# Row tiles loaded first, the input norm's stages in another order, and the 64-row tile of four projections as plain fp32 on two column tiles

**Profiler page.** The page is one execution under the profiler, slowest core; times in us unless marked ns, Lnnn a source line. Parts: engine busy times, 40 slices in busy tenths (PEclk is TensorE's granted clock), DMA queues, the critical chain, the costliest instruction groups (busy, mean ns, idle before and its releaser), DMA issues.

```text
span 946.8 us, 15593 instructions
## 1 busy us (share of the span) xinstructions
PE 902.6 (95%) x6373; PEld 563.4 (60%) x6373; DVE 393.8 (42%) x680; ACT 278.3 (29%) x352; POOL 59.0 (6%) x64
## 2 busy tenths in 40 slices
PE   7999999899999999989999999999999999989795
PEld 5998777688999888754443444443444344433351
DVE  7478789678998655573111100111010121101005
ACT  2344023454423752153122221222221222122020
POOL 1000000000000000043010000000000000000000
PEclk8999999999999999979999999999999999999997
DMA  9445123224333435935999999999999999999942
GB/s 341 176 140 152 66 97 133 96 83 134 134 127 110 140 128 201 423 131 147 418 418 420 420 420 421 420 421 422 422 420 422 421 421 421 421 421 422 411 163 69
DMA packets 40157, 264.43 MB, mean 279 GB/s; under 512 B 6386, under 2 KB 6642, under 8 KB 9264
## 3 DMA queue, kind: packets, MB, share of 16 engines
q1 hardware_dynamic: 35840, 254.25, 67.5%
q0 software_dynamic: 3984, 7.46, 2.2%
q10 hardware_dynamic: 288, 2.10, 0.5%
HBM read 258.51 MB, written 11.04 MB: 285 GB/s over the span
## 4 chain that ended last, share of the span: by engine, by line
PE 77%; DMA 17%; DVE 4%; ACT 1%; issue 1%; SPq 0%; ACTq 0%; DVEq 0%
PE ps L1416 18%; DMA raw_x<-wstream 16%; PE ps L1436 7%; PE ps L1154 7%; PE ps L1156 7%; PE ps L1155 7%; PE ps L1393 5%; PE ps L1363 5%; PE ps L1180 3%; PE ps L1179 3%; PE ps L1181 3%; PE ps L1204 2%; PE ps L1222 2%; PE ps L1422 1%; DVE rows_sb L745 1%; DMA ln_in_gb<-ln_in 1%
## 5 line engine op out<-in xcount | busy, mean ns | idle before, releaser
L1416 PE MATMUL ps<-raw_x,xs 128*64 128x512 f32 x1024 | 235.6, 602 | 17.4 <-DMA raw_x<-wstream 17.3
L1416 PEld LDWEIGHTS ps<-raw_x,xs 128*64 128x64 f32 x1024 | 71.0, 137 | 134.8 <-issue 132.5
L1436 PE MATMUL ps<-raw_x,actT 128*64 128x512 f32 x512 | 115.4, 593 | 0.0
L479 ACT ACTIVATE w_hi<-raw_dense 128x2048 fp32r<-128x2048 f32 x41 | 78.3, 1910 | 99.2 <-PE ps L1181 62.0
L705 DVE TENSOR_TENSOR w_lo<-raw_dense,w_hi 128x2048 fp32r<-128x2048 f32 x41 | 93.8, 2287 | 32.2 <-ACT w_hi L479 32.1
L810 DVE SCALAR_TENSOR_TENSOR cT_sb<-uT_sb,conv_par,cT_sb 128x350 f32<-128x350 f32 x210 | 106.0, 573 | 0.6
L1154 PE MATMUL ps<-hT_hi,w_hi 128*128 128x320 f32 x320 | 100.4, 314 | 0.2 <-issue 0.2
L1156 PE MATMUL ps<-hT_hi,w_lo 128*128 128x320 f32 x320 | 99.0, 309 | 0.0
L1155 PE MATMUL ps<-hT_lo,w_hi 128*128 128x320 f32 x320 | 99.0, 309 | 0.0
L965 DVE TENSOR_TENSOR onehot<-iota_r,rankm 128x192 bf16<-128x192 f32 x33 | 11.8, 358 | 175.4 <-PE ps L1393 175.3
L1393 PEld LDWEIGHTS ps<-onehot,h1b 128*128 128x128 bf16 x2304 | 69.1, 98 | 25.7 <-issue 25.7
(11 more groups left out here) (248 smaller groups left out, 1058.8 us busy)
## 6 DMA issues: line engine op xcount, KB each, us to landing
raw_x<-wstream SPq DMA_DIRECT2D x192, 1024.0 KB, 22.1
raw_dense<-wstream SPq DMA_DIRECT2D x43, 1024.0 KB, 4.8
ln_gb<-ln POOLq DMA_DIRECT2D x2, 1024.0 KB, 7.2
raw_dense<-wstream ACTq DMA_DIRECT2D x2, 1024.0 KB, 12.6
y_gathered<-y_tok SPq DMA_DIRECT2D x2, 1024.0 KB, 7.1
const<-consts SPq DMA_DIRECT2D x1, 1297.5 KB, 15.5
rows_sb<-x SPq DMA_DIRECT2D x2, 512.0 KB, 3.8
ln_in_gb<-ln_in SPq DMA_DIRECT2D x1, 1024.0 KB, 9.3
```

The lines of the kernel that those rows point to most:

```text
L479: go(whi[:, i % 2, :], raw_d[:, i % RAW_D, :], ACT.Copy).then_inc(ss("hi_ready"), 1)
L1416: i = mm(ps[64 * h:64 * h + 64, 1 + odd, :], x, w[h][:, k, :], start=half == 0 and k == 0, stop=half == 1 and k == 3)
L1436: i = mm(ps[64 * h:64 * h + 64, 4 + par, :], a, w[:, f, h, :], start=j == 0 and f == 0, stop=j == 1 and f == 1)
```

**Old kernel.**

| what | value |
|---|---|
| median of 3 runs | 949.81 us (948.92 to 949.93) |
| profiled execution | 948.58 us, span 946.8 us |
| TensorE busy | 902.6 us (95%) |
| TensorE weight loads | 563.4 us (60%) |
| VectorE busy | 393.8 us (42%) |
| ScalarE busy | 278.3 us (29%) |
| GpSimd busy | 59.0 us (6%) |
| HBM | 285 GB/s over the span |
| chain that ended last, by engine | PE 77%, DMA 17%, VectorE 4%, ScalarE 1% |

**Computes.**

```python
h = layer_norm(x, ln_in_g, ln_in_b)            # 256 + 64 rows of 1024
z = h @ w_in                                   # 1024 x 6144: q | k | v | g | glu | ga | gb
q, k = rotary(q, pos), rotary(k, pos) * DK ** -0.5
u = glu[..., :1024] * sigmoid(glu[..., 1024:])
# branch A: retention over q, k, v with 4 heads, group norm, * silu(g), @ w_ret_out
# branch B: depthwise conv of width 31 over u, layer norm, silu, @ w_conv_out
a = (sigmoid(ga) * y_ret + sigmoid(gb) * y_conv) @ w_out
h = layer_norm(ALPHA * h + a, ln1_g, ln1_b)
m = hier_moe(h)                                # 32 experts with FF = 512, two for each row
pe = (p @ w_ple_proj) * sigmoid(h @ w_ple_gate)
y = layer_norm(ALPHA * h + m + pe, ln2_g, ln2_b)
```

**Modification.** Five things change. All three row tiles of `x` are loaded before the norm's constants, and the input norm does the statistics of all tiles, then all normalizations, then all low parts, the low part of the first weight chunk last. The first wide chunk is written as three passes (high by high, low rows, low weights), each behind its own wait, and the filler matmuls that keep TensorE busy get other counts. In the row halves of Q, K, V and the output projection the 64-row tile multiplies in plain fp32 from the raw chunk, 256 channels on each half of the array's columns, in place of three fp32r products of 512 channels; GpSimd makes the fp32 rows for it (`hT_s`). The 64-row tile of the gate is split over two column tiles likewise. As the raw chunk is now read by TensorE, its slot is refilled on `pe_done` and no longer on `lo_ready`, and whatever reads the 64-row results (rotary, copy of V, merge, sigmoid) reads two halves of 64 partitions.

```diff
...
 TAP_GROUPS = ((1, 2), (3, 4), (5, 6, 7))
-WARM = (16, 6, 9, 3, 5, 0, 0, 0, 15, 5)
+WARM = (19, 3, 3, 1, 5, 0, 0, 0, 15, 5)
 GAMMA = [1.0 - 2.0 ** (-5.0 - h) for h in range(HEADS)]
...
     hT = [a.put("hT_hi", [128, KT, TOK], R), a.put("hT_lo", [128, KT, TOK], R)]
...
@@ -303,11 +304,18 @@
         b = (0, 2, 6)[t]
         return ps[0:ROWS[t], b:b + 2, :].rearrange("p b c -> p (b c)")
 
-    def rowsT_psum(t):
+    def rowsT_psum(t, sample_bank=0):
 
         if ROWS[t] == 64:
-            return ps[:, 0, :].rearrange("p (k c) -> p k c", k=KT)
+            return ps[:, sample_bank, :].rearrange("p (k c) -> p k c", k=KT)
         return ps[:, 4 + 2 * t:6 + 2 * t, :].rearrange("p b (k c) -> p (b k) c", k=KT // 2)
+
+    def split_columns(t, bank):
+
+
+        if ROWS[t] == 128:
+            return [(ps[:, bank, :], slice(0, 512))]
+        return [(ps[64 * h:64 * h + 64, bank, 0:256], slice(256 * h, 256 * h + 256)) for h in range(2)]
 
     def place_of(m, odd, j):
 
...
             sp.dma_start(rows[0:ROWS[t], t, :], x[128 * t:128 * t + ROWS[t], :]).then_inc(x_in[t], 16)
-            if t == 1:
+            if t == 2:
                 sp.dma_start(ln_in_gb[:], ln_in.unsqueeze(0).broadcast_to([128, 2, D_MODEL])).then_inc(ss("ln_in_in"), 16)
         sp.dma_start(const[:, 0:C_MASK], consts[:, 0:C_MASK]).then_inc(ss("ident_in"), 16)
...
@@ -341,22 +349,19 @@
                 sp.dma_start(triu[:], triangle).then_inc(ss("const_in"), 16)
         with sp.Fori(1, 10) as n:
             for i in range(RAW_D):
-                sp.wait_ge(ss("lo_ready"), n * RAW_D + (i - RAW_D + 1))
+                sp.wait_ge(ss("pe_done"), n * RAW_D + (i - RAW_D + 1))
                 sp.dma_start(raw_d[:, i, :], wstream[ds(n * RAW_D + i, 1)].rearrange("a p c -> (a p) c")).then_inc(raw_d_in[i], 16)
-        sp.wait_ge(ss("lo_ready"), 40 - RAW_D + 1)
+        sp.wait_ge(ss("pe_done"), 40 - RAW_D + 1)
         sp.dma_start(raw_d[:, 0, :], wstream[40]).then_inc(raw_d_in[0], 16)
 
         sp.wait_ge(ss("m_ready"), 4)
         for l in range(6):
             sp.dma_start(raw_x[l][:], wstream[DENSE + l + SWAP_FIRST[l]]).then_inc(raw_x_in[l], 16)
         for i in (GATE0, GATE0 + 1):
-            sp.wait_ge(ss("lo_ready"), i - RAW_D + 1)
+            sp.wait_ge(ss("pe_done"), i - RAW_D + 1)
             sp.dma_start(raw_d[:, i % RAW_D, :], wstream[i]).then_inc(raw_d_in[i % RAW_D], 16)
         for l in range(6, RING):
-            if l < 8:
-                sp.wait_ge(ss("lo_ready"), SPLIT - 1 + (l - 6))
-            else:
-                sp.wait_ge(ss("pe_done"), SPLIT - 1 + (l - 8) // 2)
+            sp.wait_ge(ss("pe_done"), SPLIT - 1 + (l - 6) // 3)
             sp.dma_start(raw_x[l][:], wstream[DENSE + l + SWAP_FIRST[l]]).then_inc(raw_x_in[l], 16)
 
         def fetch(r, b, swap=SWAP):
...
         pool.dma_start(b_route[:], route_b).then_inc(ss("route_in"), 16)
+        pool.wait_ge(ss("hT_lo"), TILES)
+        nc.gpsimd.tensor_tensor(hT_s[:], *(z[:, :, SEQ:TOK].bitcast(F) for z in hT), ALU.add).then_inc(ss("sample_ready"), 1)
         pool.wait_ge(ss("wide_free"), 2 + 8)
...
             act.wait_ge(ss("hT_psum"), t + 1)
-            go(hT[0][:, :, 128 * t:128 * t + ROWS[t]], rowsT_psum(t), ACT.Copy).then_inc(ss("hT_hi"), 1)
+            go(hT[0][:, :, 128 * t:128 * t + ROWS[t]], rowsT_psum(t, 2), ACT.Copy).then_inc(ss("hT_hi"), 1)
 
         for t in range(TILES):
             root(t)
-        hT_high(0)
         hi(0)
-        hT_high(1)
-        hT_high(2)
+        for t in range(TILES):
+            hT_high(t)
 
         def head_copies(h):
             act.wait_ge(ss("heads_T"), h + 1)
...
                 for t in range(TILES):
-                    go(vrow[0:ROWS[t], t, (b - 2) * 512:(b - 1) * 512], ps[0:ROWS[t], triple(b)[t], :], ACT.Copy).then_inc(ss("v_ready"), 1)
+                    for src, cols in split_columns(t, triple(b)[t]):
+                        m = go(vrow[0:ROWS[t], t, (b - 2) * 512:(b - 1) * 512][:, cols], src, ACT.Copy)
+                    m.then_inc(ss("v_ready"), 1)
             if 2 <= i <= 9:
                 if i == 2:
                     act.wait_ge(ss("conv_in"), 32)
...
         def merge_in(blk, t):
-            rr = rows[0:ROWS[t], t, 512 * blk:512 * blk + 512]
-            stt(out=rr, in0=rr, scalar=ALPHA, in1=ps[0:ROWS[t], triple(blk)[t], :], op0=ALU.mult, op1=ALU.add).then_inc(ss("out_evac"), 1)
+            for src, cols in split_columns(t, triple(blk)[t]):
+                rr = rows[0:ROWS[t], t, 512 * blk:512 * blk + 512][:, cols]
+                i = stt(out=rr, in0=rr, scalar=ALPHA, in1=src, op0=ALU.mult, op1=ALU.add)
+            i.then_inc(ss("out_evac"), 1)
 
         def merge_begin(t):
             if t < 2:
...
             cols = slice(128 * t, 128 * t + ROWS[t])
-            tt(hT[1][:, :, cols], rowsT_psum(t), hT[0][:, :, cols].bitcast(F), ALU.subtract).then_inc(ss("hT_lo"), 1)
-            if t == 0:
-                lo(0)
-
-        layer_norm(ln_in_gb, "ln_in_in", "h_rows", ln_tmp, x_begin, h_low)
+            tt(hT[1][:, :, cols], rowsT_psum(t, 2), hT[0][:, :, cols].bitcast(F), ALU.subtract).then_inc(ss("hT_lo"), 1)
+
+        for t in range(TILES):
+            x_begin(t)
+        dve.wait_ge(ss("ln_in_in"), 16)
+        for t in range(TILES):
+            dve.wait_ge(ss("root_out"), t + 1)
+            link(V.reciprocal(rstd[:, t:t + 1], rstd[:, t:t + 1]))
+            norm_tile(t, ln_in_gb, "h_rows", ln_tmp, rows[0:ROWS[t], t, :])
+        for t in range(TILES):
+            h_low(t)
+        lo(0)
         dve.wait_ge(ss("conv_in"), 32)
         dve.wait_ge(ss("const_in"), 32)
 
...
 
         def rotary(w, t):
-            q, bank = ROWS[t], triple(w)[t]
-            src = ps[0:q, bank, :].rearrange("p (h a d) -> p h a d", h=HEADS, a=2)
-            cos = const[0:q, C_COS + 64 * t:C_COS + 64 * t + 64]
-            sin = const[0:q, C_SIN + 64 * t:C_SIN + 64 * t + 64].unsqueeze(1).broadcast_to([q, HEADS, 64])
-            cos8 = cos.unsqueeze(1).broadcast_to([q, 2 * HEADS, 64])
-            A = rot[0:q, 0, :].rearrange("p (h a d) -> p h a d", h=HEADS, a=2)
-            Bv = rot[0:q, 1, :].rearrange("p (h a d) -> p h a d", h=HEADS, a=2)
-            out = qk[0:q, w, t, :].rearrange("p (h a d) -> p h a d", h=HEADS, a=2)
-            tt(rot[0:q, 0, :].rearrange("p (g d) -> p g d", d=64), ps[0:q, bank, :].rearrange("p (g d) -> p g d", d=64), cos8, ALU.mult).then_inc(ss("dve_step"), 1)
+            n, heads = (HEADS, 1) if ROWS[t] == 128 else (HEADS // 2, 2)
+            cols = n * DK
+            src8 = ps[:, triple(w)[t], 0:cols].rearrange("p (g d) -> p g d", d=64)
+            src = ps[:, triple(w)[t], 0:cols].rearrange("p (h a d) -> p h a d", h=n, a=2)
+            cos = const[:, C_COS + 64 * t:C_COS + 64 * t + 64]
+            sin = const[:, C_SIN + 64 * t:C_SIN + 64 * t + 64].unsqueeze(1).broadcast_to([128, n, 64])
+            A = rot[:, 0, 0:cols].rearrange("p (h a d) -> p h a d", h=n, a=2)
+            Bv = rot[:, 1, 0:cols].rearrange("p (h a d) -> p h a d", h=n, a=2)
+            tt(rot[:, 0, 0:cols].rearrange("p (g d) -> p g d", d=64), src8,
+               cos.unsqueeze(1).broadcast_to([128, 2 * n, 64]), ALU.mult).then_inc(ss("dve_step"), 1)
             tt(Bv[:, :, 0, :], src[:, :, 1, :], sin, ALU.mult).then_inc(ss("dve_step"), 1)
             link.n += 2
             tt(Bv[:, :, 1, :], src[:, :, 0, :], sin, ALU.mult).then_inc(ss("row_free"), 1)
             dve.wait_ge(ss("dve_step"), link.n)
             dve.wait_ge(ss("row_free"), 6 + TILES * w + t + 1)
-            tt(out[:, :, 0, :], A[:, :, 0, :], Bv[:, :, 0, :], ALU.subtract).then_inc(ss("qk_rows"), 1)
-            tt(out[:, :, 1, :], A[:, :, 1, :], Bv[:, :, 1, :], ALU.add).then_inc(ss("qk_rows"), 1)
+            q = ROWS[t]
+            for h in range(heads):
+                p = slice(64 * h, 64 * h + q)
+                out = qk[0:q, w, t, cols * h:cols * h + cols].rearrange("p (h a d) -> p h a d", h=n, a=2)
+                for a, op in ((0, ALU.subtract), (1, ALU.add)):
+                    last = h == heads - 1
+                    tt(out[:, :, a, :], A[p, :, a, :], Bv[p, :, a, :], op).then_inc(ss("qk_rows") if last else ss("dve_step"), 1)
+                    link.n += not last
+            dve.wait_ge(ss("dve_step"), link.n)
             dve.wait_ge(ss("qk_rows"), 2 * (TILES * w + t + 1))
 
         def head_scale(h):
...
             m.then_inc(ss("pe_done"), 1)
 
-        def row_half(c, par, src, banks, first, last, k0, tile_done=None):
+        def row_half(c, slot, par, src, sample, banks, first, last, k0, tile_done=None):
 
             pe.wait_ge(ss("lo_ready"), c + 1)
             w = [q[:, par, :].rearrange("p (k c) -> p k c", k=4) for q in (whi, wlo)]
             for t in range(TILES):
                 q = ROWS[t]
+                if q < 128:
+                    wr = raw_d[:, slot, :].rearrange("p (k c) -> p k c", k=4)
+                    for k in range(4):
```

(50 more changed lines are left out.)

**Estimate beforehand.** TensorE was taken to bound the kernel up to the experts, DMA among them. Gains of 5 us (start) and 8 (64-row tile), less 1.3 (VectorE, merge and copies), gave 11.7 us, so 938 us, range 931 to 944.

**Outcome.** The edit saved 1.1% of the run time.

The changed kernel takes 940.69 us (median of 5 runs, 935.02 to 941.18) against 949.81 us for the kernel before (5 runs, 948.82 to 950.57; its trace is of a separate execution of 948.58 us). The ratio is 0.9891 with a 95% interval of 0.9865 to 0.9916: 9.1 us faster, where 11.8 had been forecast. The execution that the profiler took is the 935.02 us one, the fastest of the five, with a span of 933.2 us against 946.8; its trace shows 13.6 us gained. The other four took 938.87 to 941.18 us. So there are two questions: where the 13.6 us come from, and what takes up to 6 us of them back in most executions.

The account below looks back on a forecast made before the run.

Parts of the forecast that it names:

- The feared outcome of 958 us: Row halves: column tiles don't overlap at 256 columns, each takes 3.8 us, not 2.7; slower by over 0.2%: 3% chance.
- The start: Before the first wide matmul: normalizations back to back end near 19.5 us, first pass near 22 instead of 27.17; saves 5 us.
- The 64-row tile, in plain fp32 on two column tiles: Row halves: 16 instructions of 256 columns take 1.9 to 2.2 us, not 2.7; saves 0.5 to 0.8 in each of 12.
- merge and copies: Results of the 64-row tile: merging and copying them in two parts costs 0.3 us.
- VectorE as the next limit: Row halves of Q, K, V: VectorE's 59.46 us of work stand in some 62 us, may hold back about 1 us.
- The 64-row tile of the gate among the experts: Experts stage: what this tile saves is absorbed by the DMA, whose engines are full at 420 GB/s.

**Why the prediction was right, and the steps that it missed.**

The forecast was 938 us in a range of 931 to 944, and the time is 940.69 us, 9.1 us faster than before. The two parts of the gain were sized well; a cost that comes and goes from one execution to the next had no place in the sum. That the number came within 3 us is in part luck: the work saved was sized 1 to 2 us low, and the clock loss, which was not thought of, works the other way. The feared outcome of 958 us, two column tiles that don't overlap at 256 columns, did not occur.

**The main cause: TensorE begins 4 to 6 us earlier and has 7.3 us less to do, ahead of a stage that DMA bounds.** TensorE was busy for nearly all of the time before the experts, and the experts stage kept its length: from the first expert product to the last it took 468.8 us before and 467.7 after, and 467.2 to 469.9 in all ten traces of both kernels and their variants. What was taken out ahead of it moved the end. In the profiled execution the lead was 12.2 us at the first expert and 13.6 at the end of the span.

**The start, forecast as 5 us.** All row tiles loaded first, the norm's stages back to back and the first chunk in three passes brought the first wide matmul from 27.17 to 20.91 us, and the later stages kept that: convolution and Q start 6.2 to 6.3 us earlier (101.5 to 95.3 us for Q). Part of it is the clock. Between 11 and 21 us the kernel before had the lower level for 6.8 us in this trace and the changed kernel for none. Where both had it for 3.4 us, in two further traces of each start, the first wide matmul moved from 26.0 and 26.2 us to 21.6 and 21.9. So the new start is worth 4.1 to 4.6 us at equal clock, and 6.2 in the best case. The forecast had the normalizations end near 19.5 us and the first pass begin near 22; the last transposes began at 19.52 and the pass at 20.91. The term was right in mechanism and size, though not by way of the clock, which it saw only as a delay in the new kernel; which of the loads, the order of the norm, the three passes and the filler counts gives how much was not tried.

**The 64-row tile, in plain fp32 on two column tiles, forecast as 0.5 to 0.8 us in each of 12 halves.** Two column tiles do overlap at 256 columns: 16 instructions take 1.88 us, and with 0.1 us of delay at each border 2.1 us replace 2.7. The stage of Q, K and V shrank from 67.7 us (101.5 to 169.2) to 62.4 us (95.3 to 157.7), 5.3 us in eight halves, 0.66 each. Output projection and norm gave 2.0 us in four (366.4 to 403.8 before, 356.4 to 391.8 after). That is 7.3 us where 8 were forecast less 0.3 for merge and copies.

**VectorE as the next limit, forecast to cost 1 us: this step was wrong.** Its low parts held TensorE back for 1.1 us in all, in the kernel before and in the changed one alike, and in a wide chunk and not in Q, K, V; 50.83 us of work in the 57 us from 95 to 152 us left room enough. Its share of busy time was high, but it held nothing up.

**The 64-row tile of the gate among the experts, forecast as absorbed.** That held within 1 to 2 us: TensorE's waits for the experts' weights rose from 17.3 to 24.2 us, and the stage took 467.2 to 468.2 us in the four traces with both parts of the change and 468.8 to 469.9 us in the six others. Why it is a little shorter with both parts, and with neither alone, is open.

**What was missing: TensorE's clock at the hand-off from V to the heads.** TensorE idles there for 1.8 us and then for 0.85 us, since ScalarE has to copy V, and then Q and K, out of PSUM. In seven of eight traces without fillers there, the granted clock then falls to its lower level of 1.2 GHz, in five of them for 10.2 us; wide matmuls then take 0.47 us for 0.31, and the heads take 37.5 us instead of 33.1. With six filler matmuls in the two gaps, and no other edit, the changed kernel took 936.2 us where it had taken 941.2 in an earlier series, and the clock kept its upper level in the trace. The change didn't make this loss: the kernel before gains 4.2 us from the same fillers (953.4 to 949.1 us, 17 and 12 runs of one series), and one of its own traces, at 953.13 us, shows 10.1 us of low clock in the same place. It did bear on how large the change looked. In the first comparison the kernel before had five runs within 948.8 to 950.6 us, and its trace, a separate execution of 948.58 us, shows no low clock there, while four of five of the changed kernel's took 938.9 to 941.2 us, as its trace with 10.2 us of low clock does. That the five runs were without the loss is inferred from their times; they have no traces.

One pair of executions has the same low time everywhere ahead of the experts, 3.4 us at the start, 10.2 in the heads and 13.7 around the routing: 953.13 us before and 939.88 us after. The change is worth 13.3 us there, of which 4.1 lie at the start, 5.3 in Q, K, V, 2.0 in output projection and norm, 0.1 around the routing and 1.8 in the experts. The medians with the fillers in both kernels give 12.9 us, and the pair with the short loss in the heads in both gives 948.73 - 935.02 = 13.7 us, though its clock is not equal at the start and around the routing. The forecast of 11.8 us was thus 1 to 2 us low for the work and 3 us high for the measured difference.

The Trainium skill's page "TensorE: Matmul & The Clock Gate" says in its section "What's actually happening" that what decides the clock runs freely and doesn't reset when a kernel starts, so that the point of a change depends on where the first matmuls land. The traces fit that and don't prove it: one and the same kernel shows no low clock at the hand-off in one execution, 3.5 us in another and 10.1 us in a third, with the same idle stretches before them. The same page of the Trainium skill advises, in its section "Why this matters for your kernels", to leave no long idle gap between bursts of matmuls. Here none at the hand-off was longer than 1.83 us, and the measurement decides: two gaps of 1.8 and 0.85 us around 1.2 us of small transposes were enough.

**The parts don't add up in the medians.** With the new start alone the kernel took 948.3 us and with the 64-row tile alone 947.5 us, where the kernel before took 952.2 and both together 941.2: 3.9 and 4.7 us against 11.0. The loss in the heads doesn't explain that, as the traces of both parts and of the whole have it alike (37.5, 37.4 and 37.5 us for the heads). Up to the heads the parts do add up: 6.1 and 5.6 us ahead of the 948.58 us execution, and 11.5 together. What differs in the traces is the stretch from the router to the first expert, 30.2 and 30.3 us for the parts against 28.6 for the whole, and the experts, 469.1 and 469.4 against 468.1. But this stretch took 30.2 us in a trace of the whole change with fillers as well, so it varies with the execution, and with one trace for each part the explanation is a suggestion. The times of the start alone show how wide such differences are: three of seven executions, at a mean clock of 0.986 to 0.989, took 939.5 to 942.2 us; the other four, at 0.979 or 0.980, took 948.3 to 949.5. None of the three has a trace.

What stays open is which property of an execution decides between none, 3.5 and 10.2 us of low clock at the hand-off, and why the kernel before stayed within 1.8 us in the first comparison and spread up to 956 us in the later ones. The three later series ran on three different chips, and whether the chip has a part in it was not tried; on one of them the kernel before took 948.73 us with 3.5 us of low clock and 953.13 us with 10.1, so the chip alone doesn't decide. The stretch from the router to the first expert, too, took 27.3 to 30.3 us: 27.3 and 27.4 with 6.8 us of low clock, 28.3 to 30.2 with 13.7, and 30.3 with 17. So the clock has a part there, but not alone by its total, and no filler was tried there.

**What to carry to other kernels.**

Work taken off the bounding engine ahead of a stage bound by DMA arrived at the end in full here, and what it is worth was read well from the start-to-start distances of its matmuls, not from their durations. Before trusting a difference of half a per cent, compare the granted clock of the same stage in both traces, in more than one execution: 5 us of 940 came and went with it, and 1 to 2 us of the gain at the start were the clock's too. Where TensorE waits a microsecond or two for a copy out of PSUM and small matmuls follow, try filler matmuls of just that length; here six of them were worth about half as much as the whole change in its first comparison.

**What was not expected of the hardware.**

- Idle stretches of 1.8 and 0.85 us, with 1.2 us of transposes between them, were followed by 10.2 us at the lower clock in five of eight traces without fillers, by some 3.5 us in two, and by none in one. With fillers in the gaps there was none in either of two traces.
- Two column tiles in plain fp32 still overlap fully when each matmul has only 256 columns: 0.12 us an instruction against 0.24 us for 512 columns, although each still loads its own weights.
- Changing between fp32r on the whole array and plain fp32 on column tiles cost only about 0.1 us each time.
